# Third norm's rows turned before their deviation is known; router in four column groups; first expert's rows by a product in SBUF

**Profiler page.** How to read it: one execution, slowest core, us unless ns; L and a number is a source line. 1 busy time by engine, 2 the same in 40 slices (tenths; PEclk the granted TensorE clock), 3 DMA queues, 4 the chain that set the end, 5 groups by cost and what they waited for, 6 DMA issues and landing times.

```text
span 1226.1 us, 16159 instructions
## 1 busy us (share of the span) xinstructions
PE 1193.5 (97%) x6567; PEld 1035.1 (84%) x6567; DVE 966.0 (79%) x887; ACT 806.2 (66%) x867; POOL 37.2 (3%) x77
## 2 busy tenths in 40 slices
PE   7999999999998999999999999999999999999996
PEld 6899999989997877888888888888888888888885
DVE  5687444458898679888889879888888888888887
ACT  3736564435697477777777768768777777777772
POOL 3000000000000000010000000001001001001000
PEclk9999999999999999999999999999999999999999
DMA  9254544443283469999999999999999999999991
GB/s 248 89 166 144 172 141 157 149 138 104 66 299 112 147 223 361 370 350 376 386 363 380 376 367 351 388 374 362 386 373 356 393 368 344 393 376 346 395 359 51
DMA packets 171533, 346.26 MB, mean 282 GB/s; under 512 B 7059, under 2 KB 59635, under 8 KB 171419
## 3 DMA queue, kind: packets, MB, share of 16 engines
q1 hardware_dynamic: 168515, 335.34, 76.5%
q0 software_dynamic: 2736, 9.19, 3.0%
q10 hardware_dynamic: 199, 0.62, 0.2%
HBM read 336.87 MB, written 10.44 MB: 283 GB/s over the span
## 4 chain that ended last, share of the span: by engine, by line
PE 90%; DVE 7%; ACT 1%; DMA 1%; issue 1%; ACTq 0%; POOLq 0%; POOL 0%; DVEq 0%
PE bank L1348 39%; PE bank L1372 20%; PE bank L1183 19%; PE bank L1214 6%; DVE cacc L1637 3%; PE bank L1357 2%; PE bank L1168 1%; PE bank L1107 1%; DVE w_lo L1454 1%; DMA spool<-in_state_pool_dram 1%; PE bank L1145 1%; DVE sg L1534 1%; DVE cacc L1658 0%; DMA xg_rows<-rows_dram,row_in 0%; PE bank L1280 0%
## 5 line engine op out<-in xcount | busy, mean ns | idle before, releaser
L1454 DVE TENSOR_TENSOR w_lo<-raw,w_hi 128x2048 fp32r<-128x2048 f32 x309 | 704.0, 2290 | 163.6 <-ACT w_hi L777 162.5
L777 ACT CAST w_hi<-raw 128x2048 fp32r<-128x2048 f32 x309 | 589.0, 1916 | 247.3 <-PE bank L1348 80.6
L1348 PE MATMUL bank<-w_hi,xg_hi 128*128 128x512 f32 (+1 forms) x768 | 292.6, 381 | 0.1
L1348 PE MATMUL bank<-w_lo,xg_hi 128*128 128x512 f32 (+1 forms) x768 | 288.9, 376 | 0.0
L1348 PE MATMUL bank<-w_hi,xg_lo 128*128 128x512 f32 (+1 forms) x768 | 288.9, 376 | 0.0
L1183 PE MATMUL bank<-x_hi,w_hi 128*128 128x304 f32 (+1 forms) x544 | 165.7, 305 | 5.8 <-DVE x_lo L1541 3.7
L1348 PEld LDWEIGHTS bank<-w_hi,xg_lo 128*128 128x128 f32 x768 | 144.4, 188 | 29.1
L1348 PEld LDWEIGHTS bank<-w_hi,xg_hi 128*128 128x128 f32 x768 | 144.4, 188 | 28.0 <-issue 0.2
L1348 PEld LDWEIGHTS bank<-w_lo,xg_hi 128*128 128x128 f32 x768 | 144.5, 188 | 27.8
L1183 PE MATMUL bank<-x_hi,w_lo 128*128 128x304 f32 (+1 forms) x544 | 164.1, 302 | 0.0
L1183 PE MATMUL bank<-x_lo,w_hi 128*128 128x304 f32 (+1 forms) x544 | 163.9, 301 | 0.0
(11 more groups left out here) (245 smaller groups left out, 1072.5 us busy)
## 6 DMA issues: line engine op xcount, KB each, us to landing
raw<-in_moe_w_gate_dram SPq DMA_DIRECT2D x88, 1024.0 KB, 7.1
raw<-in_moe_w_up_dram SPq DMA_DIRECT2D x88, 1024.0 KB, 7.4
raw<-in_moe_w_down_dram SPq DMA_DIRECT2D x88, 1024.0 KB, 7.5
raw<-in_conv_w_dram SPq DMA_DIRECT2D x12, 1024.0 KB, 5.2
raw<-in_ffn_w_gate_dram SPq DMA_DIRECT2D x11, 1024.0 KB, 5.4
raw<-in_ffn_w_up_dram SPq DMA_DIRECT2D x11, 1024.0 KB, 5.3
raw<-in_ffn_w_down_dram SPq DMA_DIRECT2D x11, 1024.0 KB, 4.9
sums_dram<-acc SPq DMA_DIRECT2D x3, 512.0 KB, 3.7
```

The lines of the kernel that those rows point to most:

```text
L777: act.copy(w_hi[t % HIGH][:], raw[raw_slot(t)][:]).then_inc(hi_ready, 1)
L1348: done = pe.matmul(bank[:, 0:w], x[:, f, :], m[:, c, :], start=(f == 0 and k == 0), stop=(f == KC - 1 and k == 2))
L1454: dve.tensor_tensor(w_lo[raw_slot(t)][:], raw[raw_slot(t)][:], w_hi[t % HIGH][:], ALU.subtract).then_inc(split_ready, 1)
```

**Old kernel.**

| | before |
|---|---|
| median of 3 runs | 1229.29 us (1227.47 to 1233.86) |
| the profiled execution's own time | 1228.05 us |
| its span in the trace | 1226.1 us |
| PE busy | 1193.5 us (97%) |
| DVE busy | 966.0 us (79%) |
| ACT busy | 806.2 us (66%) |
| mean granted TensorE clock | 0.998 of full speed |
| share of the chain that ended last | PE 90%, DVE 7%, ACT 1%, DMA 1% |

**Task.**

```python
def layer_norm(x, g, b):
    mu = mean(x); xc = x - mu; var = mean(xc * xc)
    return xc * rsqrt(var + 1e-5) * g + b

x = layer_norm(ALPHA * x + conv_module(x), ln_mix_g[1], ln_mix_b[1])
# moe_swiglu(x):
logits = x @ router                       # 1024 -> 8
top_v, top_i = top_k(logits, 2)
probs = softmax(top_v)
gate = sum(one_hot(top_i, 8) * probs)
y = sum_e gate[:, e] * ((silu(x @ wg[e]) * (x @ wu[e])) @ wd[e])
x = layer_norm(ALPHA * x + y, ln_ffn_g[1], ln_ffn_b[1])
```

**Patch.** The router's weights are multiplied by the norm's gain once, early, and the part of the logits that comes from the norm's shift is put into `base` in the second norm. The router's product takes the centred chunks before their deviation is known; it writes four groups of 32 columns (output partitions 0, 32, 64, 96), two chunks in each, and a product with `quad` adds the groups and turns them. The centred chunks are multiplied by the gain (4 on ACT, 4 on DVE), turned to rows, and scaled on the way out of PSUM by the reciprocal deviation of each token, which is itself turned by PE. The logits are scaled in the same way. The first expert's rows come from a product of `xn` with a float32 selection in SBUF instead of from DRAM. The norm's shift is added to them when they leave PSUM; for all rows it is added in the first expert, where rows and residuals are also stored. The count and the search for the rows of the experts move to behind the first expert's first gate block. The fillers behind the variance of this norm and in the routing, and an indirect DMA ahead of the first one, are gone.

```diff
+        X_JOBS = [(i, half) for half in range(2) for i in range(3)]
...
-                sp.wait_ge(xg_landed, 16)
+                    sp.wait_ge(rows_added, i + 1)
+                    sp.dma_start(rows_dram[P * i:P * i + n, :], acc[0:n, i, :]).then_inc(rows_stored, 16)
+
+            def store_sums():
                 for i in range(3):
                     n = OUT_ROWS[i]
-                    sp.wait_ge(acc_ready, 2 * i + 2)
-                    sp.dma_start(sums_dram[P * i:P * i + n, :], acc[0:n, i, :]).then_inc(sums_stored, 16)
-                sp.dma_start(sums_dram[NM:NM + P, :], acc[:, 0, :]).then_inc(sums_stored, 16)
+                    sp.wait_ge(acc_ready, i + 1)
+                    sp.dma_start(sums_dram[P * i:P * i + n, :], xn[0:n, i, :]).then_inc(sums_stored, 16)
...
                         if j == RAW:
+                            sp.wait_ge(sel_ready, 2)
+                            sp.dma_start(shift_row[:], ln_mix_b[1, :].partition_broadcast(P)).then_inc(shift_landed, 16)
+                        elif j == 24:
                             store_rows()
+                        elif j == TE:
+                            store_sums()
...
-            pool.wait_ge(var_done, 4)
-            pool.indirect_dma_start(hn_all[:], None, x_prompt[0], rows(any_row[:], 0)).then_inc(warmed, 16)
             pool.wait_ge(rows_stored, 48)
-            pool.wait_ge(in_ready, 1)
-            fetch(0, 0)
             pool.wait_ge(in_ready, 2)
             for e in range(1, E):
                 pool.wait_ge(gathered, 2 * e)
...
-            norm(3, ACT.Exp)
+            z, n, g, b = norms[3]
+            preload(ACT.Sqrt)
             for c in range(KC):
-                act.wait_ge(yg_done, KC * 3 + c + 1)
-                act.activation(norms[3][0](c), norms[3][0](c), ACT.Identity,
-                               bias=v(norms[3][3] + c)).then_inc(y_done, 1)
-
+                act.wait_ge(xc_done, KC * 3 + c + 1)
+                act.activation(sq[:, c, 0:n], z(c), ACT.Square).then_inc(sq_done, 1)
+            for c in range(ZG_ACT):
+                act.mul(cacc[:, c, :], z(c), v(g + c)).then_inc(zg_a, 1)
+            act.wait_ge(var_done, 4)
+            act.activation(rs[:, 0:n], ps[1][:, 0:n], ACT.Sqrt, bias=eps[:, 0:1]).then_inc(std_done, 1)
+            preload(ACT.Exp)
+
+            act.wait_ge(rs_ready, 2)
             for k, (i, half) in enumerate(X_JOBS):
                 n = OUT_ROWS[i]
                 act.wait_ge(turned, T_XJ + k + 1)
                 cols = slice(half * HALF, (half + 1) * HALF)
-                act.copy(xn[0:n, i, cols], ps[(3 + k) % 8][0:n, :]).then_inc(rows_copied, 1)
+                act.activation(xn[0:n, i, cols], ps[(3 + k) % 8][0:n, :], ACT.Copy,
+                               scale=rs_tok[0:n, i:i + 1]).then_inc(rows_copied, 1)
             act.wait_ge(gap_ready, 1)
             act.activation(prob[:, :, 1:2], prob[:, :, 0:1], ACT.Exp).then_inc(exp_done, 1)
+            act.wait_ge(rows_copied, len(X_JOBS))
             preload(ACT.Silu)
-            for k, (i, half) in enumerate(X_JOBS):
-                n = OUT_ROWS[i]
-                act.mul(acc[0:n, i, half * HALF:(half + 1) * HALF], ps[(3 + k) % 8][0:n, :],
-                        ALPHA).then_inc(acc_ready, 1)
...
+            def first_rows(half):
+
+                act.wait_ge(gathered, half + 1)
+                for c in range(4):
+                    f = 4 * half + c
+                    last = act.activation(xg_hi[:, f, :], ps[1 + half][:, c * P:(c + 1) * P], ACT.Identity,
+                                          bias=v(V_MB + KC + f))
+                last.then_inc(xg_hi_done, 1)
+
+            def residual_rows(i):
+
+                n = OUT_ROWS[i]
+                act.wait_ge(rows_added, i + 1)
+                act.mul(xn[0:n, i, :], acc[0:n, i, :], ALPHA).then_inc(acc_ready, 1)
...
+                    if isinstance(r, int):
+                        first_rows(j - EARLY_TILES)
...
-                keep_busy(KEEP_BUSY, 3 if L == 0 else 7)
+                if L == 3:
+                    pe.wait_ge(router_ready, 4)
+                    for c in range(KC):
+                        q = 32 * (c % 4)
+                        last = pe.matmul(ps[2][q:q + 32, 0:NM], router_wide[:, c, :], z(c),
+                                         start=(c < 4), stop=(c >= 4))
+                        if c >= 4:
+                            last.then_inc(routed, 1)
+                    return
+                if L == 1:
+                    pe.wait_ge(router_ready, 2)
+                    for c in range(KC):
+                        last = pe.matmul(ps[7][:, BASE:BASE + E], mean_mat[:], offset[:, c, :],
+                                         start=(c == 0), stop=(c == KC - 1))
+                    last.then_inc(base_done, 1)
+                keep_busy(KEEP_BUSY if L != 1 else 6, (3, 6, 7, 7)[L])
...
-            pe.wait_ge(router_landed, 16)
-            pe.wait_ge(z_done, Z_BEFORE[3] + KC)
-            for c in range(KC):
-                pe.wait_ge(y_done, KC + c + 1)
-                last = pe.matmul(ps[0][0:E, 0:NM], router[:, c, :], zT[:, c, META:NT],
-                                 start=(c == 0), stop=(c == KC - 1))
-            last.then_inc(routed, 1)
+            pe.wait_ge(std_done, 4)
+            for t in range(3):
+                m = OUT_ROWS[t]
+                last = pe.transpose(ps[1][0:m, t * P:(t + 1) * P], rs[:, P * t:P * t + m], ident[:])
+            last.then_inc(std_turned, 1)
             for k, (i, half) in enumerate(X_JOBS):
-                if k == 1:
-
+                if half == 0:
+                    pe.wait_ge(zg_a, min(4, ZG_ACT))
+                else:
+                    pe.wait_ge(zg_v, KC - ZG_ACT)
+                n = OUT_ROWS[i]
+                for c in range(4):
+                    last = pe.transpose(ps[(3 + k) % 8][0:n, c * P:(c + 1) * P],
+                                        cacc[:, 4 * half + c, P * i:P * i + n], ident[:])
+                last.then_inc(turned, 1)
+                if k == 0:
                     pe.wait_ge(logits_out, 1)
                     for t in range(3):
                         m = OUT_ROWS[t]
-                        last = pe.transpose(ps[2][0:m, t * E:(t + 1) * E], logits_t[:, P * t:P * t + m],
-                                            ident[0:E, 0:E])
+                        last = pe.matmul(ps[2][0:m, t * E:(t + 1) * E], logits_t[:, P * t:P * t + m], quad[:],
+                                         start=True, stop=True)
                     last.then_inc(logits_turned, 1)
-                n = OUT_ROWS[i]
...
-            keep_busy(4, bank=1)
+
             pe.wait_ge(mask_ready, 1)
             for i in range(3):
...
-            keep_busy(6, bank=2)
...
                     if j == 0:
-                        pe.wait_ge(acc_ready, 6)
+                        pe.wait_ge(rows_copied, len(X_JOBS))
                     elif j == 1:
                         pe.wait_ge(found_moved, len(FINDS))
                     pe.wait_ge(silu_done, n * NB + (FC + max(0, j - 1)))
                     rows_block(ps[(j + 1) % 2], j, g)
+                    if j == 0 and isinstance(n, int) and n == 0:
+                        for k in range(3):
+                            m = OUT_ROWS[k]
+                            done = pe.matmul(ps[5][:, 256:256 + E], ones[0:m, :], taken[0:m, k, :],
+                                             start=(k == 0), stop=(k == 2))
+                        done.then_inc(counted, 1)
+                        find_rows(0, 0)
+                        find_rows(0, 1)
...
             pe.wait_ge(sel_ready, 1)
-            for i in range(3):
-                n = OUT_ROWS[i]
-                last = pe.matmul(ps[1][:, 0:3], sel[0:n, 0, i, :], row_cols[0:n, i, 0:3],
-                                 start=(i == 0), stop=(i == 2))
-            last.then_inc(first_found, 1)
-            keep_busy(11, bank=2)
-            for k in range(3):
-                n = OUT_ROWS[k]
-                last = pe.matmul(ps[2][:, 0:E], ones[0:n, :], taken[0:n, k, :], start=(k == 0), stop=(k == 2))
-            last.then_inc(counted, 1)
-            pe.wait_ge(acc_ready, 4)
-            find_rows(0, 0)
-            keep_busy(4, bank=3)
-            gather_turn(0)
-            find_rows(0, 1)
+            for half in range(2):
+                pe.wait_ge(rows_copied, 3 + 3 * half)
+                for c in range(4):
+                    f = (4 * half + c) * P
+                    for i in range(3):
+                        n = OUT_ROWS[i]
+                        last = pe.matmul(ps[1 + half][:, c * P:(c + 1) * P], xn[0:n, i, f:f + P],
+                                         sel_first[0:n, i, :], start=(i == 0), stop=(i == 2))
+                last.then_inc(gathered, 1)
...
+            dve.tensor_reduce(quad[:], ident[:].rearrange("p (j e) -> p e j", j=4)[:, 0:E, :], AX.X,
+                              ALU.add).then_inc(router_ready, 1)
...
```

(156 more changed lines are left out.)

11 lines of the change are left out of this document (1 added, 10 removed).

**Outcome.** New time over old: 1.0115, so slower.

| | before | after |
|---|---|---|
| median, of 4 runs each | 1229.18 us (1227.47 to 1233.86) | 1247.49 us (1237.51 to 1248.66) |
| ratio after to before, 95% interval | | 1.0115 [1.0076, 1.0153] |
| the profiled execution's own time | 1228.05 us | 1248.66 us |
| its span | 1226.1 us | 1246.6 us |
| PE busy | 1193.5 us | 1213.7 us |

Slower by 1.15% (the two medians alone stand at 1.0149). To read the traces against each other, cut each span at three marks: the start of the third norm's variance product, the first product of the first expert (446.49 and 454.56 us in the timelines), and the start of the 72 products in a row that open the second expert.

The account below looks back on a forecast made before the run. Experts were taken as paced by PE, behind one chain of waits. PE starting 6.5 us earlier, less 2.5 and 0.5, nets 3.5 to 4 us, or about 6.5 with overlapping groups (likelier): 1223.0 us, 8 in 10 between 1218.5 and 1228.5.

Parts of the forecast that it names:

- the row product: Ahead of the first expert, replacing lookup and fetch: 24 float32 products of 128 columns, 48 entries at 0.12 us, 5.3 us.
- the sum: From variance to first expert: PE starts 6.5 us earlier, net 3.5 to 4 us; with overlapping column groups about 6.5 us.
- the other case: Routing without fillers: clock halves, product and first expert's start at half speed about 10 us, 1236 us; slower 0.09.
- The sentence on the other side: Routing and first expert: PE idles, clock halves about 10 us, stores and row sums delay tiles; 1236 us, slower 0.09.
- DVE's row sums: Inside the first expert: added row sums on DVE, busy nearly all that stretch, may cost another 0.5 us.
- the router's column groups overlap: Router behind the variance: four column groups overlap, 4 us falls to 1 or 2, gain about 6.5 us; held likelier.
- The selection ends: Routing, column groups one after another: picking experts and slots starts near 434.1 us, about 0.5 us of waiting gone.
- The count and the search for rows: Moved inside the first expert: the count and 24 search entries at 0.09 us each, giving 2.5 us back.

**Why the prediction was wrong.**

Forecast were 1223.0 us and a likely gain; measured were 1247.49 us against 1229.18, a ratio of 1.0115 [1.0076, 1.0153]. Between the two profiled executions lie 20.5 us: 9.75 of them ahead of the change, which are no cost of it (see below), and 10.75 behind the third norm's variance, which are.

**The main cause is the granted clock of TensorE.** The change took PE's fillers out of the routing. PE is then idle for 1.08 us ahead of the product that picks the first expert's rows; 1.3 us into the product the granted clock falls to 1.2 GHz and stays there for 17 us. The product takes 14.05 us. With six fillers alone put back into that gap it takes 8.26 us, the clock stays at full in the whole of the routing and the expert's first blocks, the first expert starts 19.06 us after the third norm's variance instead of 24.42 (26.10 before), and at the second expert 6.9 us are back of the 8.6 that were lost up to there. The times of the runs agree: the changed kernel's three runs with a mean granted clock of 0.985 to 0.987 took 1246.8 to 1248.66 us, the fourth with 0.995 took 1237.51. The Trainium skill, "TensorE: Matmul & The Clock Gate", section "What's actually happening", says that the default state is throttled and that activity releases it; the trace agrees in kind: with eleven fillers behind a gap of 1.91 us the clock was back after 3 us, with the row product behind a gap of 1.08 us after 17. What about that product holds the clock down for so long was not isolated.

**The step that failed** is that the sum took the row product and the first expert's start at full clock although the fillers were gone. The prediction named the other case (the clock halves for about 10 us, 1236 us, with stores and row sums making the expert wait), and gave slower 0.09, without a reason. The trace of the kernel before shows no fall in that stretch. But it has 37 fillers (74 entries) between 424 and 444 us, so it could not show what their absence does. What came was 17 us at half clock. The price named for that case was close for an early start: with ten fillers ahead of the changed kernel's first transposes, seven of ten runs took 1238.4 to 1239.5 us.

**The store order** is the second cause. The sentence on the other side named stores as well, but the sum held only 0.5 us for DVE's row sums. The row stores stand in SP's queue ahead of load 24 and wait 9.7 us for sums: no weight load was issued from 498.6 to 509.6 us, and behind the residual stores PE's chain waited 17.75 us for one load and came back at half clock. With fillers in place, the rows stored before load 30 and the residuals before load 48, the first expert took 100.59 us instead of 106.17.

**The row product** was mis-sized too, at 5.3 us from fillers of 0.12 us an entry (48 entries at that price are 5.8); at full clock it took 8.26 us, 0.17 an entry. Why its entries take longer was not isolated: the transposes just ahead of it, whose weights also change every time, take 0.12 an entry (20 in 2.33 us).

**The other terms.** That the router's column groups overlap was held likelier, and they do: 1.11 us instead of 4.04, a factor of 3.6. On the Trainium skill's page "TensorE: Matmul & The Clock Gate", section "Measured speedup vs the span model", three column tiles gain 2.38 times; the trace agrees in kind and has four. The selection ends 10.4 us after the variance's start instead of 18.1; by the prediction's sum for groups that overlap it would be about 11.5. For that case it forecast a net gain of 6.5 us behind 3.0 lost inside the expert, so the expert would start about 9.5 us sooner; with the clock held it starts 7.0 us sooner, and the row product's size is the difference. The count and the search for rows cost 2.24 us inside the expert (0.15 and 2.09), forecast 2.5.

**Two terms were in no sum.** First, the constants grew by 64 bytes, which moved every buffer behind them. With 64 unused bytes alone the kernel before also took 96.36 us an expert instead of 96.05 and 684.45 us from the second expert to the end instead of 682.20; the changed kernel took 684.32. That is the 2.1 us behind the first expert. Second, the start: in some executions PE is slow until about 31 us, and everything behind starts 7 to 10 us later. The profiled execution after had it (8.5 us, and with a dip of the clock at 49 to 52 us 9.75), the one before had not. The change is not needed for it: the kernel before falls into two groups, 15 of 31 later runs at 1227.1 to 1229.1 us and 16 at 1233.8 to 1237.7, and with the change's start code alone it is four and six of ten. Whether the change makes it more frequent stays open. At equal starts the change costs 10 to 11 us: 10.75 by the traces, behind the variance, and 1238.4 to 1239.5 us against 1227.1 to 1229.1 with an early start. Of the four runs after, most likely all started late (the quickest by its clock of 0.995, without a trace), of the four before at most one, so the ratio holds some of that chance.

With fillers in the gap and both stores later, the whole change is worth little: 0.9974 [0.9942, 1.0006]. In the traces it is 1.7 us ahead of before behind the variance: 7.0 us won in the routing, 3.2 lost in the first expert, where the search for rows and one more dip of the clock stand, and 2.1 lost to the place of the buffers. Within each of the two groups its runs are some 3 us quicker than those of the kernel before (three at 1224.5 against 1227.1 to 1229.1, seven at 1231.5 to 1235.2 against 1233.8 to 1237.7).

**What to carry to other kernels.**

When a change shortens a serial stretch, list the gaps of TensorE that it leaves and what kind of work follows each: here, behind a gap of one us, small products and the start of an expert ran at half the clock for 17 us, and six fillers in the gap prevented it. Put a store into the queue of the loads only where its data are long ready: here the queue issued nothing while a store waited 9.7 us. A profile is one execution; compare the granted clock of all runs before taking its falls for the rule. Align traces at marks ahead of and behind the change before reading a difference of the ends.

**What the runs showed of the hardware.**

- A gap of PE of 1.08 us or of 1.91 us was followed by the half clock within 2.5 us of its start, the first in both profiles that have it. Gaps of 1.1 us elsewhere, as between the norm's mean and its variance in the same profile, were not. Whether the narrow products ahead of the routing gap matter was not tried.
- The same gap is followed by a fall in one execution and not in another: of the 1.83 us gap near 40 to 49 us that all eight profiles have, three show a dip of some 3 us behind it, of the 1.93 us gap near 190 to 200 us two.
- The clock also dips behind the 24 narrow bf16 products of the search for rows (27 columns, 0.09 us each): in three profiles the 48 products behind take 12.97 to 12.98 us instead of 11.2. In the one with the six fillers alone the clock does not dip there.
- At the start of the kernel the records give a granted clock of 1.00 while the same four transposes take 1.06 us instead of 0.63; durations are the safer sign there.
- The place of the operands in SBUF changes TensorE's pace. With buffers moved by 0, 32 and 64 bytes an expert of 33 tiles takes 96.05, 95.87 and 96.36 us (the 32 bytes came with the change's start code, not alone). The cause was not sought.
